# Gate and norm rows through DRAM in a two-block, one-core kernel, and the layer boundary in token tiles

### What is the reference?

```python
def first_block(x, c, norm_g, w_ada, b_ada, ..., w_out, final_g):
    c_act = jax.nn.silu(c)
    for l in range(DEPTH):                        # DEPTH = 2
        mod = c_act @ w_ada[l] + b_ada[l]
        shift, scale, gate = jnp.split(mod, 3, axis=-1)
        h = _rmsnorm(x, norm_g[l]) * (1.0 + scale[:, None, :]) + shift[:, None, :]
        z = h @ w_in[l]
        ...
        y = jnp.concatenate([o_fft, o_na, o_ret, o_cv], axis=-1) @ w_out[l]
        x = x + gate[:, None, :] * y              # x: 256 tokens x 2048
    return _rmsnorm(x, final_g)

def second_block(x, c, ctx, ...):
    ...                                           # layer 0 pooling, layer 1 attention
        x = x + gate[:, None] * rms_norm(y_lat, post_norm[i])
        if need_ctx_out:
            ctx = ctx + gate_c * rms_norm(y_ctx, post_norm[i])
    return x
```

### What was edited?

The gate columns are multiplied once by the identity, which gives 8 or 16 rows of 128 channels; ScalarE copies these out of PSUM and stores them to a DRAM tensor `rows_d`, from which each 512-wide row is loaded with a partition stride of zero, so that all 128 partitions receive it. `final_g` takes the same way. ScalarE issues these stores and loads. At the boundary between the layers the residual, square, root, diagonal and x turn go by token tile, and a root of one element stands ahead of the squares. The diff, cut to these parts:

```diff
-        diag = ptr[:, 0, :]
-        row = dec[:, :]
+        gate_rows = (dec[:, :], ptr[:, 0, :])
...
+        def as_rows(r, c0=0, c1=KT, n=1):
+
+            a = rows_d[r:r + n, c0 * P:c1 * P].rearrange("v (c p) -> c v p", p=P)
+            return a if n > 1 else a[:, 0, :]
+
+        def wide_row(r, q, n=1):
+
+            return bass.AP(rows_d.tensor, r * D + q * GRP, [[0, P], [1, n * GRP]])
...
-                    pe.wait_ge(xn_ok, l + 1)
                     pe.wait_ge(ada_read, 4 + 6 * l)
-                    for n in range(8):
-                        for kk in range(2):
-                            for t in range(TT):
+                    for t in range(TT):
+                        pe.wait_ge(xn_ok, 2 + t)
+                        for n in range(8):
+                            for kk in range(2):
                                 k = 2 * n + kk
                                 mm = pe.matmul(ps[:, n, kk * SEQ + t * P:kk * SEQ + (t + 1) * P],
                                                x2[:, t, k * P:(k + 1) * P], turn_d[:, t * P:(t + 1) * P],
                                                start=True, stop=True)
-                        mm.then_inc(xT_ps, 1)
+                            if t == TT - 1:
+                                mm.then_inc(xT_ps, 1)
...
+                def turn_gate(half):
+
+                    pe.wait_ge(t_row, 4 * l + 2 * half)
+                    pe.wait_ge(ada_read, ada_event(l, (GATE_AT[l], OUT_STEP + 1)[half]) + 1)
+                    mm = pe.matmul(ps[0:8, 7, 0:P], mod[:, 0, 32 + 8 * half:40 + 8 * half], ident, start=True, stop=True)
+                    if l == 0 and half == 0:
+                        mm = pe.matmul(ps[0:KT, 7, P:2 * P], cl("final_g", 0, KT), ident, start=True, stop=True)
+                    mm.then_inc(t_row, 1)
...
                         pe.wait_ge(ft_lo, l * NCH + NCH)
+                        turn_gate(0)
...
-                def row_of(n):
-
-                    pe.wait_ge(dg_ok, n + 1)
-                    if n > 4 * l:
-                        pe.wait_ge(row_ok, n)
-                    pe.matmul(ps[:, 7, :], ones[:, :], diag, start=True, stop=True).then_inc(row_ps, 1)
...
                 for q in range(4):
                     ada_first(OUT_STEP + 2 * q)
-                    row_of(l * 4 + (2 * q if l else q))
...
                             ada_first(OUT_STEP + 2 * q + 1)
-                            if l:
-                                row_of(4 * l + 2 * q + 1)
+                            if q == 1:
+                                turn_gate(1)
...
-            def gate_row(v, q, bank_):
-
-                pe.matmul(ps[:, bank_, :], ones[:, :], dg2(v, q), start=True, stop=True).then_inc(t_ps, 1)
...
+                            pe.wait_ge(t_gp, 1)
+                            pe.wait_ge(t_row, 8)
+                            for v in range(2):
+                                mm = pe.matmul(ps[0:KT, 1, v * P:(v + 1) * P], mod[:, v, 32:48], idm, start=True, stop=True)
+                            mm.then_inc(t_row, 1)
...
-                    rsqrt_std(var_ok, l + 1, small[:, 42:44], std_ok)
+                    act.activation(small[:, 62:63], small[:, 44:45], ACT.Sqrt)
+                    for t in range(TT):
+                        act.wait_ge(res_ok if t else ssum_ok, 4 if t else 3)
+                        done, n = (ssq_ok, 8) if t else (ssum_ok, 4)
+                        act.activation(sp_[:, t, :], x2[:, t, 3 * GRP:D], ACT.Square, accum_out=small[:, 56 + 4 * t:57 + 4 * t]
+                                       ).then_inc(done, 1)
+                        act.wait_ge(done, n)
+                        act.activation(small[:, 40 + t:41 + t], small[:, 56 + 4 * t:57 + 4 * t], ACT.Sqrt,
+                                       bias=small[:, 42 + t:43 + t], scale=1.0 / D).then_inc(std_ok, 1)
...
-                    if t >= OUT_STEP and (t - OUT_STEP) % 2 == 0:
+                    if t == SMALL_STEP:
+                        act.wait_ge(t_row, 4 * l + 1)
+                        if l == 0:
+                            act.activation(gain_staged[0:KT, :], ps[0:KT, 7, P:2 * P], ACT.Copy)
+                        act.activation(staged[0:8, :], ps[0:8, 7, 0:P], ACT.Copy).then_inc(t_row, 1)
+                        act.wait_ge(t_row, 4 * l + 2)
+                        act.dma_start(as_rows(1 + l, 0, 8), staged[0:8, :]).then_inc(dg_ok, 16)
+                        if l == 0:
+                            act.dma_start(as_rows(0), gain_staged[0:KT, :]).then_inc(dg_ok, 16)
+                    if t == OUT_STEP:
+                        act.wait_ge(dg_ok, 32 * l + 32)
+                        act.wait_ge(rt_p, l * HEADS + HEADS)
+                        act.dma_start(gate_rows[0], wide_row(1 + l, 0)).then_inc(row_ok, 16)
+                        act.wait_ge(na_pv, l * HEADS + HEADS)
+                        act.dma_start(gate_rows[1], wide_row(1 + l, 1)).then_inc(row_ps, 16)
+                    if t == OUT_STEP + 3:
+                        act.wait_ge(t_row, 4 * l + 3)
+                        act.activation(staged[0:8, :], ps[0:8, 7, 0:P], ACT.Copy).then_inc(t_row, 1)
+                        act.wait_ge(t_row, 4 * l + 4)
+                        act.dma_start(as_rows(1 + l, 8), staged[0:8, :]).then_inc(dg_ok, 16)
+                    if t in (OUT_STEP + 4, OUT_STEP + 6):
                         q = (t - OUT_STEP) // 2
-                        n = l * 4 + (2 * q if l else q)
-                        act.wait_ge(row_ps, n + 1)
-                        if q:
-                            act.wait_ge(res_ok, l * 4 + q)
-                        act.activation(row, ps[:, 7, :], ACT.Copy).then_inc(row_ok, 1)
-                        if q and l:
-                            scaled_squares(q - 1)
-                        elif q:
-                            squares(4 + q - 1, q - 1)
-                    elif l and t > OUT_STEP:
+                        act.wait_ge(dg_ok, 32 * l + 48)
+                        act.wait_ge(gated, l * 4 + q - 1)
+                        act.dma_start(gate_rows[q % 2], wide_row(1 + l, q)).then_inc(row_ps if q % 2 else row_ok, 16)
+                    if l and t in (OUT_STEP, OUT_STEP + 3, OUT_STEP + 5, OUT_STEP + 7):
                         q = (t - OUT_STEP) // 2
-                        act.wait_ge(row_ps, 4 + 2 * q + 2)
                         if q:
                             act.wait_ge(xg_ok, q)
-                        act.activation(frow, ps[:, 7, :], ACT.Copy).then_inc(row_ok, 1)
+                        act.dma_start(frow, wide_row(0, q)).then_inc(t_ps, 16)
+                    if t > OUT_STEP and (t - OUT_STEP) % 2 == 0:
+                        q = (t - OUT_STEP) // 2
+                        act.wait_ge(res_ok, l * 4 + q)
+                        if l:
+                            scaled_squares(q - 1)
+                        else:
+                            squares(4 + q - 1, q - 1)
...
                 if l + 1 < DEPTH:
                     his(0, base + SLOTS_A, (l + 1) * STEPS, (0, 1, 2))
                     act.wait_ge(res_ok, l * 4 + 4)
-                    squares(l * 4 + 7, 3)
...
-            def gate_diagonals():
-
-                act.wait_ge(t_gp, 1)
+            def gates_to_rows():
+
+                st_ = gate2(0, 0)[0:KT, 0:2 * P]
+                act.wait_ge(t_row, 9)
                 act.wait_ge(p_olo, 8)
-                act.wait_ge(tabs_in, 32)
+                act.activation(st_, ps[0:KT, 1, 0:2 * P], ACT.Copy).then_inc(t_row, 1)
+                act.wait_ge(t_row, 10)
+                act.dma_start(as_rows(3, 0, KT, 2), st_.rearrange("c (v p) -> c v p", v=2)).then_inc(dg_ok, 16)
+
+            def gate_rows_in():
+
+                act.wait_ge(dg_ok, 96)
                 for v in range(2):
                     for q in range(4):
-                        for j in range(4):
-                            ins = act.activation(dg2(v, q)[:, j * P:(j + 1) * P], idm, ACT.Copy,
-                                                 scale=mod[:, v, 32 + 4 * q + j:33 + 4 * q + j])
-                ins.then_inc(t_dg, 1)
+                        act.dma_start(gate2(v, q), wide_row(3 + v, q)).then_inc(t_ps, 16)
...
+                    if kind == "out" and i == 1 and s == 6:
+                        gate_rows_in()
...
-                dve.wait_ge(row_ok, l * 4 + (2 * q if l else q) + 1)
+                dve.wait_ge(row_ps if q % 2 else row_ok, 32 * l + 16 * (q // 2) + 16)
...
-                dve.tensor_tensor(g_, y, bc(row, TT), ALU.mult).then_inc(gated, 1)
+                dve.tensor_tensor(g_, y, bc(gate_rows[q % 2], TT), ALU.mult).then_inc(gated, 1)
...
+            def last_of_first_layer():
+
+                dve.wait_ge(ssq_ok, 7)
+                link(dve.tensor_reduce(small[:, 40:42], small[:, 53:61].rearrange("p (t q) -> p t q", q=4)[:, :, 0:3], AX_X,
+                                       ALU.add))
```

(95 more changed lines are left out.)

### Where does the old version spend its time?

The page is one execution under the profiler, slowest core; times in us unless marked ns, Lnnn a source line. Parts: engine busy times, 40 slices in busy tenths (PEclk is TensorE's granted clock), DMA queues, the critical chain, the costliest instruction groups (busy, mean ns, idle before and its releaser), DMA issues.

```text
span 2242.2 us, 32987 instructions
## 1 busy us (share of the span) xinstructions
PE 2148.4 (96%) x13650; PEld 1801.0 (80%) x13650; DVE 1486.7 (66%) x1914; ACT 962.2 (43%) x1353; POOL 201.0 (9%) x385
## 2 busy tenths in 40 slices
PE   5979999999889999999999999999999989999997
PEld 3768878887878878876888888787777989988876
DVE  0445879876655888865796666667776878445654
ACT  2324555554334554555632222223446444444443
POOL 2201111100011111100010100000100001000000
PEclk8989999999999999999999999999999999999999
DMA  9989787787598777776484645554875788422253
GB/s 372 400 262 322 275 308 242 273 299 253 158 308 295 251 275 250 240 276 234 146 306 157 218 131 190 159 180 150 281 258 174 230 261 280 135 66 66 89 188 132
DMA packets 225453, 509.57 MB, mean 227 GB/s; under 512 B 36064, under 2 KB 40288, under 8 KB 222752
## 3 DMA queue, kind: packets, MB, share of 16 engines
q1 hardware_dynamic: 170320, 300.23, 40.3%
q0 software_dynamic: 54304, 202.79, 26.4%
q10 hardware_dynamic: 688, 4.55, 0.5%
HBM read 499.13 MB, written 8.39 MB: 226 GB/s over the span
## 4 chain that ended last, share of the span: by engine, by line
PE 76%; DMA 10%; DVE 8%; ACT 3%; issue 2%; SPq 1%; POOL 0%; DVEq 0%; ACTq 0%; POOLq 0%
PE ps L775 22%; PE ps L776 21%; PE ps L777 21%; DMA w_raw<-in_w_in 3%; PE ps L831 3%; DMA ada_raw<-in_ada_w 3%; DVE ada_acc L2176 2%; DVE wl L2256 1%; PE ps L1437 1%; DMA rsw<-in_ada_w 1%; ACT wh L1541 1%; DMA w_raw<-in_mla_in 1%; DMA w_raw<-in_w_out 1%; PE ps L963 1%; DMA ada_fourth<-in_ada_w 1%
## 5 line engine op out<-in xcount | busy, mean ns | idle before, releaser
L2263 DVE TENSOR_TENSOR wl<-w_raw,wh 128x1024 fp32r<-128x1024 f32 x280 | 334.2, 1222 | 228.2 <-ACT wh L1541 227.4
L1541 ACT ACTIVATE wh<-w_raw 128x1024 fp32r<-128x1024 f32 x280 | 291.5, 1056 | 377.2 <-PE ps L777 249.2
L1594 ACT ACTIVATE wh<-w_raw 128x1024 fp32r<-128x1024 f32 x220 | 230.8, 1058 | 433.8 <-PE ps L777 383.6
L2256 DVE TENSOR_TENSOR wl<-w_raw,wh 128x1024 fp32r<-128x1024 f32 x220 | 266.8, 1221 | 176.9 <-ACT wh L1594 176.5
L775 PE MATMUL ps<-hh,wh 128*128 128x256 f32 x1280 | 372.7, 291 | 8.4 <-DVE hl L2316 7.7
L776 PE MATMUL ps<-hh,wl 128*128 128x256 f32 x1280 | 362.1, 283 | 0.0
L777 PE MATMUL ps<-hl,wh 128*128 128x256 f32 x1280 | 361.6, 282 | 0.0
L2176 DVE SCALAR_TENSOR_TENSOR ada_acc<-ada_raw,cpad,ada_acc 128x1024 f32<-128x1024 f32 x264 | 330.9, 1280 | 17.7 <-DMA ada_raw<-in_ada_w 15.6
L775 PEld LDWEIGHTS ps<-hh,wh 128*128 128x128 f32 x1280 | 243.7, 190 | 33.1 <-issue 20.8
L775 PE MATMUL ps<-wh,act_hl 128*128 128x512 f32 x640 | 256.6, 401 | 0.2 <-DVE wl L2256 0.2
L776 PE MATMUL ps<-wh,act_hl 128*128 128x512 f32 x640 | 253.3, 396 | 0.0
(11 more groups left out here) (383 smaller groups left out, 3332.9 us busy)
## 6 DMA issues: line engine op xcount, KB each, us to landing
ada_raw<-in_ada_w POOLq DMA_DIRECT2D x272, 512.0 KB, 5.2
w_raw<-in_w_in SPq DMA_DIRECT2D x208, 512.0 KB, 5.7
w_raw<-in_pool_in SPq DMA_DIRECT2D x72, 512.0 KB, 4.6
w_raw<-in_w_out SPq DMA_DIRECT2D x64, 512.0 KB, 5.5
w_raw<-in_mla_in SPq DMA_DIRECT2D x56, 512.0 KB, 4.7
ada_fourth<-in_ada_w POOLq DMA_DIRECT2D x48, 512.0 KB, 6.0
w_raw<-in_pool_out SPq DMA_DIRECT2D x48, 512.0 KB, 4.9
w_raw<-in_mla_out SPq DMA_DIRECT2D x32, 512.0 KB, 3.8
```

Of the source, the lines that this page charges most:

```text
L1541: act.activation(wh[:, g % RING, :], w_raw[:, g % RING, :], ACT.Copy).then_inc(w_hi, 1)
L1594: act.activation(wh[:, r, :], w_raw[:, r, :], ACT.Copy).then_inc(w_hi, 1)
L2256: dve.tensor_tensor(wl[:, r, :], w_raw[:, r, :], wh[:, r, :].bitcast(F32), ALU.subtract).then_inc(w_lo, 1)
L2263: dve.tensor_tensor(wl[:, g % RING, :], w_raw[:, g % RING, :], wh[:, g % RING, :].bitcast(F32), ALU.subtract).then_inc(w_lo, 1)
```

### What were the times without the change?

| | |
|---|---|
| device time, median of 3 runs | 2238.98 us (2238.47 to 2240.07) |
| profiled execution | 2243.8 us, span 2242.2 us |
| TensorE matmul busy (PE) | 2148.4 us, 96% |
| VectorE busy (DVE) | 1486.7 us, 66% |
| ScalarE busy (ACT) | 962.2 us, 43% |
| mean DMA rate | 227 GB/s, 509.57 MB |
| a load of `w_out`, 512 KB, issue to landing | 5.5 us (median of 64) |

### Faster or slower?

The edit hardly moved the run time (-0.27%).

| | before | after | ratio (95% interval) |
|---|---|---|---|
| device time, 8 runs each | 2240.91 us | 2235.03 us (2229.70 to 2242.15) | 0.9973 (0.9960 to 0.9985) |
| second occasion (17 and 5 runs) | 2243.28 us | 2231.18 us | 0.9943 (0.9930 to 0.9956) |
| third occasion (17 and 6 runs) | 2242.12 us | 2231.71 us | 0.9952 (0.9936 to 0.9968) |

The measured change is -5.9 us where -17 us were forecast, and 2235.03 us lies above the range. Of the first eight times of the changed kernel the profiled one is the slowest, 2242.15 us; the others lie between 2229.70 and 2236.17 us.

A forecast was written before the change was run, and what follows sets the result against it. TensorE, busy 96% of the span, was taken to bound the kernel in all three places. Row products (15.3 us) plus layer boundary (1.5 us) summed to 17 us gained: 2222 us, range 2215 to 2230 us.

The forecast's parts named there:

- 15.3 us for the row products: Layers and pooling stage: twenty row products off TensorE save 17.2 us, seven 128-column products replacing them cost 1.9 us.
- 1.5 us for the layer boundary: Between the layers: earlier table load saves 1.28 us; with tile 1's square, scale and diagonal off, about 1.5 us gained.
- a row product taken off TensorE shortens the stretch by about its price: Output projections and pooling stage: work TensorE no longer does shortens the span, if weights keep coming; about 0.86 us each.
- the row reads as free traffic: DMA: some 5 MB of row reads on top of 510 MB, issued a step or more ahead of their use.
- The strongest way to the other side: ScalarE's weight ring: six stores each stall it 5.5 us, 33 us lost, 2255 us; slower overall was given 0.06.

### Why was the prediction right or wrong?

**The forecast.** It was 2222 us with 2215 to 2230 us; measured were 2235.03 us against 2240.91 us, a gain of 5.9 us and not of 17. The direction was right: it is faster by 0.27% (0.15 to 0.40%). Two terms of the sum failed, 15.3 us for the row products and 1.5 us for the layer boundary, and the first measurement came out lower still than the two repeats, which gave 12.1 and 10.4 us. The main cause of the gain is the removal of the twenty row products: with the rows through DRAM and the old layer boundary the kernel took 2230.99 us against 2243.28 us, 12.3 us less.

**Held: in the first layer a row product taken off TensorE shortens the stretch by about its price.** By the starts of its neighbours a product was priced at 0.86 us, and a turn at 0.27 us; four products less and one turn more in the first layer's output projection were to give 3.2 us. In seven profiled executions, two with row products and five with each row read once from DRAM, the stretch took 108.8 us on average with the products and 105.8 us without, 3.0 us less. The averages mix two clocks; where the granted clock, the share of TensorE's full 2.4 GHz, was 1.00 all through, it was 108.1 and 105.2 us.

**Failed: the 15.3 us of the products, with the row reads as free traffic.** The step was that what TensorE no longer does shortens the span, and that some 5 MB on top of 510 MB, issued a step or more ahead, would not matter. It failed in the other two places:

- In the second layer's output projection eight products less and one turn more were to give 6.6 us, and the stretch fell only from 142.7 to 138.8 us on average, by 3.8 us. TensorE's waits grew by 0.8 us there, from 6.2 to 7.0 us, so they are not the main part of the missing 2.8 us. The rest is busy time: it fell by 4.7 us and not by 6.6, while the granted clock of the stretch was 0.98 in all five executions with rows from DRAM and 0.99 and 1.00 in the two with products. In the changed kernel's profiled execution the waits for adaptive weights were 2.66 and 2.37 us, and the clock was at its lower level (0.50, 1.2 GHz) from 1015 to 1020 us, where the second of them lies; before, the one wait for adaptive weights was 1.95 us. What such a clock costs is seen in the first layer: the changed kernel's stretch took 106.7 us at a granted clock of 0.98 and 105.2 us at 1.00. How much of the missing busy time is the clock's, and how much a price that was too high, the traces do not separate.
- In the pooling stage eight products less and two turns more were to give 6.3 us. From the end of the second layer's output projection to the end of the stretch that holds the products it took 623.3 and 623.4 us in the two executions with products and 619.5 to 619.8 us in the five without, 3.7 us less. TensorE's work fell by 6.2 us for the products and rose by 0.7 us for the turns; its waits for VectorE rose from 0.7 to 2.3 to 2.7 us.

Together the three places gave 10.5 us where 16.1 us were to be gained in them (three of the seven turns lie ahead of these stretches and take 0.8 us of it in the sum of 15.3 us).

The row reads are not free. In the second layer three rows are read beside 2 MB of saved x, and that load took 15.1 and 15.2 us without them and 17.7 to 18.8 us with them; ScalarE's waits for weights of the pooling stage's output projection rose from 4.1 and 4.2 us to between 15.2 and 17.0 us. That traffic hurts there was shown by reading every row twice, the second time into DRAM: 9.2 us slower, 4.65 us of it in the second layer's output projection. How much of what is missing is due to the first reads is not shown, nor that the clock fell because of them: TensorE's earlier arrival alone would also lengthen its waits. The Trainium skill says in "DMA: Bandwidth & Descriptors", Rules for kernel authors, that spreading transfers over issuing engines brings no bandwidth, since all run on the same 16 DMA engines and interleave. The trace agrees: with every row read twice by ScalarE, a load of `w_out` that SyncE issued took 9.9 us and not 8.2 us, and one of the adaptive weights that GpSimd issued 13.1 us and not 8.8 us (medians).

**Failed: the layer boundary.** The step was 1.5 us gained, since the table load leaves the wait and tile 1's work overlaps, with the activations later but still ahead of the projection. The first half was right: the idle time went from 6.17 to 4.77 us. The second was not. The turn by tiles completes its first PSUM bank only in its second half, the projection has to wait until four banks have been read, and TensorE idles another 2.27 us; from layer to layer it took 16.9 us and not 15.4. With the order of the turn alone put back that wait vanished. Behind it the granted clock was 0.50 to 0.53 for the first 3 us of the projection in four of the five executions with the wait, and 1.00 in the three without it. On the kernel before, the boundary alone measured a ratio of 1.0000 (0.9991 to 1.0009): the term is zero within 2 us, and the 1.5 us lost in the traces are within that. The Trainium skill gives in "ScalarE: Activation LUTs", What ACT_TABLE_LOAD costs, about 1283 ns for the load itself and a drain of about 1380 ns on top. The trace of the kernel before agrees on the load with 1.28 us and shows no drain: the load began 0.02 us behind the activation ahead of it, and the root 0.01 us behind the load, at 583.02 us.

**The size of the first measurement.** The profiled execution of the changed kernel lost 7.6 us in the first 477 us, ahead of the changed work. Eight traces put the start of the first small product between 469.75 and 477.36 us, with and without the row tensor, so this is scatter; two further occasions gave 12.1 and 10.4 us. For the seven executions of the first occasion that were not profiled it stays open where they lost their time.

**The strongest way to the other side**, that the new waits of ScalarE block the weight ring by 5.5 us per store, did not happen in this form. ScalarE issued its reads within a microsecond of the work ahead of them. Only in the pooling stage, where it issues eight reads one behind the other, did that keep it from its next weight, for 4.2 us, once. What grew, from the profiled execution before to that after, were its waits for weights of the layers' output projections to land, from 19.3 us in 7 waits to 36.1 us in 14, and most of that TensorE did not see: its own waits in the second layer's grew by 0.8 us.

### What carries over to other kernels?

A product that only spreads a row over the partitions is worth taking off a bound TensorE, and its price is read from the starts of its neighbours. But price the replacement in the stretch where it runs, by its DMA share there (0.67 before and 0.73 after in the second layer's output projection), and not by its share of all bytes (1% here). Read TensorE's waits, its busy time and its granted clock apart: time that is missing from a gain need not be a wait. And compare the stretch that holds the change, not one that also holds unchanged work with its scatter. When an order of products is changed, look at which consumer frees the PSUM banks: how soon the first bank is complete decides when it can begin.

### What did the runs show of the hardware that was not expected?

A table load does not wait for the semaphore of the activation it serves: it ran at 582.46 us, its root, which waited for VectorE, at 587.04 us. A 256 KB row, the same 2 KB read for 128 partitions, took a median of 4.9 us to land in one buffer and 8.7 us where eight were issued together. A 2 MB load of `ctx` that GpSimd issued beside three such reads of ScalarE took 11.1 to 13.0 us in five executions, and 10.1 us in the two without those reads. The clock alone can cost what a wait costs: with no wait inside it, the changed kernel's first output projection took 106.7 us at a mean granted clock of 0.98 and 105.2 us at 1.00.
